# Holding back late weight and memory loads until the first conv chain has ended, in a hybrid decoder step

### What does this kernel compute?

```python
h = rmsnorm(x, g_norm)
bg_a, cg_a, v_a, z_a, a_b, g_b, z_b, q_x, z_x = split(h @ w_in)     # (2048,1024) @ (1024,3200)
out_a = bg_a * dwconv3(cg_a * v_a) * silu(z_a)
u_b   = a_b * sigmoid(g_b)
out_b = silu(layernorm(dwconv31(u_b))) * silu(z_b)
m     = rmsnorm(mem, g_mem)                                          # (256,1024)
k, v  = m @ w_mem_k, m @ w_mem_v                                     # (1024,256) each
out_x = cross_attn(q_x, k, v) * silu(z_x)
y     = rmsnorm(x + concat(out_a, out_b, out_x) @ w_out, g_final)
```

### What was edited?

Column group 5 of `w_in`, `w_out`, the memory tiles and the memory weights are issued after the first block's conv in program order, and each of these transfers waits for a buffer `b_gate` that the last matmul of conv chain 0 writes. The helpers get a `gate` argument for that.

```diff
+        b_gate = Buf("gate")
...
-        def load_wkv():
+        def load_wkv(gate=()):
...
-                    dma("sp", stv, ..., writes=[bst])
+                    dma("sp", stv, ..., reads=list(gate), writes=[bst])
...
-                dma("pool", win[:, :, c0:c1], w_in_v[:, :, c0:c1], writes=[...],
+                dma("pool", win[:, :, c0:c1], w_in_v[:, :, c0:c1], reads=list(gate), writes=[...],
                     max_dma_last_dim=4096)
...
                     op("pe", lambda e, o=o, rhs=rhs, j=j, k=k: e.matmul(o, lhsT=dgb[:, j, k, :], rhs=rhs,
                                                                        start=(k == 0), stop=(k == 30)),
-                       reads=[b_dgb[j], c.b_ub[j]], writes=[bpc], inc=(k == 30))
+                       reads=[b_dgb[j], c.b_ub[j]], writes=[bpc] + ([c.gate] if (c.gate is not None and j == 0 and k == 30) else []),
+                       inc=(k == 30))
...
             prep_b(xh0, hT[1], b_hT[1], 0)
-            issue_win((5,))
-            load_wout()
...
                 if b == 0:
                     build_diag(1)
                     build_diag(2)
-                    mem_state["xh"] = prep_a(lambda tt: mem[tt * 128:(tt + 1) * 128, :], 2)
-                    load_wkv()
...
                 c.hook = hook_w
+                if b == 0:
+                    c.gate = b_gate
                 phase_B_conv(c)
+                if b == 0:
+                    issue_win((5,), gate=[b_gate])
+                    load_wout(gate=[b_gate])
+                    mem_state["xh"] = prep_a(lambda tt: mem[tt * 128:(tt + 1) * 128, :], 2,
+                                             prep_load(lambda tt: mem[tt * 128:(tt + 1) * 128, :], 2, gate=[b_gate]))
+                    load_wkv(gate=[b_gate])
```

More of the change, by code:

```diff
@@ L379, in load_wkv @@
                     stv = st[:].rearrange("p (k c) -> p k c", c=256)
-                    dma("sp", stv, wsrc[half * 512:(half + 1) * 512, :].rearrange("(k p) c -> p k c", p=128), writes=[bst])
+                    dma("sp", stv, wsrc[half * 512:(half + 1) * 512, :].rearrange("(k p) c -> p k c", p=128), reads=list(gate), writes=[bst])
                     for k4 in range(4):
@@ L394, in _build, with issue_win @@
         w_in_v = w_in.rearrange("(k p) c -> p k c", p=128)
-        def issue_win(groups):
+        def issue_win(groups, gate=()):
             for gi in groups:
                 c0, c1, subs = WIN_GROUPS[gi]
-                dma("pool", win[:, :, c0:c1], w_in_v[:, :, c0:c1], writes=[b_win[(gi, kc)] for kc in range(8)],
+                dma("pool", win[:, :, c0:c1], w_in_v[:, :, c0:c1], reads=list(gate), writes=[b_win[(gi, kc)] for kc in range(8)],
                     max_dma_last_dim=4096)
@@ L415, in win_group, with load_wout, prep_load @@
             raise ValueError(col)
-        def load_wout():
-            dma("pool", wout[:, :, :], w_out.rearrange("(k p) c -> p k c", p=128), writes=list(b_wout), max_dma_last_dim=4096)
-        def prep_load(src_rows, ntile):
+        def load_wout(gate=()):
+            dma("pool", wout[:, :, :], w_out.rearrange("(k p) c -> p k c", p=128), reads=list(gate), writes=list(b_wout),
+                max_dma_last_dim=4096)
+        def prep_load(src_rows, ntile, gate=()):
             xts = []
@@ L423, in prep_load @@
                 xt, bxt = xpool.get()
-                dma("sp", xt[:], src_rows(tt), writes=[bxt])
+                dma("sp", xt[:], src_rows(tt), reads=list(gate), writes=[bxt])
                 xts.append((xt, bxt))
@@ L492, in new_ctx @@
             c.hook = lambda: None
+            c.gate = None
             return c
```

### What does the profiler show before the change?

One profiled execution on the slowest core, in us unless ns is written; L12 is line 12 of the kernel. 1 busy time (PEld: TensorE's weight loads), 2 busy tenths in 40 slices (PEclk: granted clock), 3 DMA queues, 4 the chain that ended last, 5 costly groups with the idle time before them and its releaser, 6 DMA issues.

```text
span 539.2 us, 6999 instructions; the slowest of 8 cores (528.8 to 539.2 us)
## 1 busy us (share of the span) xinstructions
PE 425.6 (79%) x2665; PEld 213.2 (40%) x2665; DVE 259.1 (48%) x488; ACT 184.7 (34%) x316; POOL 66.9 (12%) x137
## 2 busy tenths in 40 slices
PE   0289843968896985889897995899878999999791
PEld 0234311444345942534352443444343444445240
DVE  0338725665296431212662863105556640266675
ACT  2235210125823332714046136513263432312621
POOL 3603200101013000300000122001000300000013
PEclk9989875996997998699897999899899999999896
DMA  8999995133015004450100065420200280100013
GB/s 193 230 194 162 210 193 116 40 106 130 1 35 199 3 13 163 141 172 1 58 21 0 1 226 184 136 79 2 78 1 0 97 290 5 44 1 0 0 40 156
DMA packets 27290, 50.17 MB, mean 93 GB/s; under 512 B 1939, under 2 KB 19147, under 8 KB 27242
## 3 DMA queue, kind: packets, MB, share of 16 engines
q1 hardware_dynamic: 17066, 30.48, 18.2%
q0 software_dynamic: 10048, 18.73, 16.2%
q10 hardware_dynamic: 144, 0.52, 0.6%
HBM read 48.65 MB, written 10.27 MB: 109 GB/s over the span
## 4 chain that ended last, share of the span: by engine, by line
PE 58%; DVE 14%; DMA 11%; ACT 9%; issue 3%; SPq 3%; POOL 1%; POOLq 0%; DVEq 0%; ACTq 0%
PE pb L468 27%; PE pb L542 13%; PE pb L856 10%; DMA xq<-w_mem_v 4%; DMA xq<-g_mem 3%; SPq L134 3%; DMA xq<-xp 3%; ACT sc L612 2%; DVE sc L716 2%; DVE sc L610 2%; PE pb L454 1%; DVE sc L608 1%; PE pb L705 1%; PE pb L1023 1%; DVE outT L615 1%
## 5 line engine op out<-in xcount | busy, mean ns | idle before, releaser
L468 PE MATMUL pb<-hT,win 128*128 128x512 bf16 x800 | 186.2, 391 | 19.0 <-DVE win L407 16.4
L468 PEld LDWEIGHTS pb<-hT,win 128*128 128x128 bf16 x800 | 78.6, 100 | 116.3 <-DVE win L407 24.7
L542 PE MATMUL pb<-ubuf,dgb 128*128 128x512 bf16 x372 | 86.1, 391 | 3.4 <-DVE dgb L892 2.5
L856 PE MATMUL pb<-wout,outT 128*128 128x512 bf16 x256 | 56.4, 379 | 2.9 <-DVE outT L720 2.9
L542 PEld LDWEIGHTS pb<-ubuf,dgb 128*128 128x128 bf16 x372 | 36.5, 100 | 49.0 <-issue 5.1
L551 DVE CAST sb<-sc 128x512 bf16<-128x512 f32 (+1 forms) x15 | 5.6, 385 | 82.4 <-ACT sb L549 82.4
L716 DVE RECIPROCAL sc<-pb 128x512 f32<-128x512 f32 x8 | 26.8, 3354 | 30.1 <-PE pb L709 30.1
L869 ACT ACTIVATE sb<-xq 128x1024 bf16<-128x1024 f32 x17 | 18.0, 1057 | 64.2 <-DVE xq L865 64.2
L856 PEld LDWEIGHTS pb<-wout,outT 128*128 128x128 bf16 x256 | 24.7, 98 | 34.0 <-DVE outT L720 5.3
L546 ACT ACTIVATE sc<-pb,bcb 128x512 f32<-128x512 f32 (+1 forms) x15 | 9.3, 622 | 70.3 <-PE pb L542 70.3
L624 ACT ACTIVATE sc<-pb 128x512 f32<-128x512 f32 (+1 forms) x15 | 8.0, 533 | 55.3 <-PE pb L468 54.6
(11 more groups left out here) (143 smaller groups left out, 495.7 us busy)
## 6 DMA issues: line engine op xcount, KB each, us to landing
xq<-xp SPq DMA_DIRECT2D x32, 512.0 KB
yp<-xq POOLq DMA_DIRECT2D x16, 512.0 KB, 3.1
xq<-ck SPq DMA_DIRECT2D x16, 256.0 KB
xq<-cv SPq DMA_DIRECT2D x16, 256.0 KB
win<-w_in POOLq DMA_DIRECT2D x2, 1536.0 KB, 39.1
win<-w_in POOLq DMA_DIRECT2D x3, 768.0 KB, 33.9
wout<-w_out POOLq DMA_DIRECT2D x1, 2048.0 KB, 68.4
win<-w_in POOLq DMA_DIRECT2D x1, 1024.0 KB, 54.5
```

The costliest lines, as they stand in the source:

```text
L468: op("pe", lambda e, pb=pb, kc=kc: e.matmul(pb[0:M, 0:nt], lhsT=win[:, kc, col:col + M], rhs=hTb[:, kc, 0:nt], start=(kc == 0), stop=(kc = ...
L542: op("pe", lambda e, o=o, rhs=rhs, j=j, k=k: e.matmul(o, lhsT=dgb[:, j, k, :], rhs=rhs, start=(k == 0), stop=(k == 30)), reads=[b_dgb[j], ...
L856: op("pe", lambda e, pb=pb, kc=kc, tt=tt, half=half: e.matmul(pb[:, 0:512], lhsT=oT[:, kc, tt * 128:(tt + 1) * 128], rhs=wout[:, kc, half ...
```

### How long did it take before?

| what | before |
|---|---|
| time, median of 2 runs | 561.71 us (539.01 and 584.4) |
| time of the profiled execution | 540.99 us |
| its span, slowest core (core 1) | 539.2 us |
| spans of the eight cores | 528.8 to 539.2 us |
| busy: PE, DVE, ACT, POOL | 79%, 48%, 34%, 12% |
| DMA packets | 50.17 MB |
| issue of `wout` on GpSimd | 23.04 us, lands 68.4 us later |
| issue of the second memory tile, the last memory weight tile on SyncE | 50.5 us, 62.89 us |

### What was expected?

The prediction took transfers and VectorE's fixed order, not TensorE, to bound the first prompt block. From 540 us, a 2.7 us gain in scaling start and perhaps 0.5 us from less contention gave about 537 us, range 531 to 544.

### Did it help?

Slower: a run takes 1.1% more time than it did.

| | before | with the change |
|---|---|---|
| time, median | 540.09 us (10 runs) | 544.95 us (11 runs) |
| ratio, 95% interval | | 1.0109 [1.0080, 1.0138] |
| span of the slowest core (core 1 in both) | 539.2 us | 544.5 us |
| VectorE starts scaling column groups 3 and 4 | 89.22 us | 94.52 us |

The change made the kernel 1.1% slower. Some runs of before, and of the first kernel under Experiments, were disturbed; the ratios leave them out, so they are not the quotients of the medians. The bytes are the same, 50.17 MB. The helpers grew, so line 468 of before is 470 now, 542 is 545, 407 is 408, 372 is 373, 443 is 445 and 551 is 555.

What follows compares the result with a forecast made beforehand.

Steps and rivals of the forecast that it cites:

- That transfers and VectorE's order bound this stage, not TensorE: First prompt block, after the conv chains: transfers and VectorE's fixed order set the next projection's start, with TensorE idle 16.42 us.
- That the sixth load waits for the first memory tile to be normalised, and is issued near 77.5 us: Five-tile staging pool, six tiles wanted: the sixth load waits for that normalisation, behind conv evictions and two GpSimd issues.
- That this tile gets 92 GB/s and lands near 85 us: Last memory-weight load, against late weights just released: 0.5 MB at 92 GB/s is 5.7 us, with latency landing near 85.
- the forecast gain: VectorE's scaling of the gate weights: starts near 86.5 instead of 89.22 us, a gain of 2.7 us.
- The prediction's own counter-case: Sixth tile drains only with the 3 MB beside it, at 193 GB/s from 75 to 93 us with casts; kernel 545 us.
- That the casts take 1.5 us and the copies (1.09 us before) leave the way: VectorE before scaling: casts take 1.5 us more, and the copies (1.09 us) now come before them.
- That less traffic before 50 us is worth 0.5 us: Start of the first prompt block: less contention before 50 us may give 0.5 us.
- That the late weights come early enough for their readers: Column group 5 of w_in and w_out: land near 92 us, well before they are used.

Runs made afterwards that it cites:

- the first kernel under Experiments: The change with its GpSimd half undone: column group 5 and w_out issued early and without a gate, the rest as in the change; ratio 1.0034 to before.

### Why was the prediction wrong?

The main cause: with the change, the last memory-weight tile (the sixth tile, 0.5 MB) is loaded at the same time as the 3 MB of late weights (column group 5 of `w_in` and `w_out`), and takes 17.4 us from its issue at 75.63 us to its casts at 93.08 us. VectorE scales column groups 3 and 4, which TensorE needs next, only after those casts, so scaling starts at 94.52 us instead of 89.22 us, and the kernel takes 544.95 us against 540.09 (ratio 1.0109 [1.0080, 1.0138]). Two runs show it. With the late weights held until the casts were done, the tile was there before its casts came up, and the kernel took 535.66 us (0.9884). With that tile loaded early into an unused buffer, and the late weights left where the change puts them, it took 535.23 us (0.9886). The time follows the start of the scaling over these kernels:

| kernel | scaling starts | against before | time | ratio to before |
|---|---|---|---|---|
| before | 89.22 us | | 540.09 us | |
| the change | 94.52 us | +5.3 us | 544.95 us | 1.0109 |
| only SyncE's loads held | 91.51 us | +2.3 us | about 543.8 us (from the ratio) | 1.0034 |
| late weights after the casts | 84.46 us | -4.8 us | 535.66 us | 0.9884 |
| sixth tile loaded elsewhere | 82.22 us | -7.0 us | 535.23 us | 0.9886 |
| only the late weights held | 74.47 us | -14.8 us | 525.99 us | 0.9723 |

The last four stand beside a before of 541.93 us; the starts are read on the slowest core of each profile. On the median of the eight cores the start moved by +5.0, +3.4, -3.7, -4.6 and -14.5 us, in the order of the table.

- **That transfers and VectorE's order bound this stage, not TensorE: right.** TensorE stood idle 16.42 us before the change and 23.69 us with it, both ended by the scaling.
- **That the sixth load waits for the first memory tile to be normalised, and is issued near 77.5 us: right.** It was issued at 75.63 us, since the conv ended 2.0 us sooner, at 71.3 us. The pool of five staging tiles held it 20 us behind the others (the fifth was issued at 55.03 us): the first memory tile was normalised at 74.79 us.
- **That this tile gets 92 GB/s and lands near 85 us: this step failed.** The term was put at 7.5 us and measured 17.4 us; those 9.9 us turn the forecast gain into the loss, since the load was issued 1.9 us sooner than forecast. The 92 GB/s were the mean of SyncE's queue over 33 us before the change, and a lone tile behind 3 MB just released got less, in two ways. Its first packet started 4.8 us after its issue, against 1.2 us in the run that held the late weights back until after the casts; what it waited for isn't shown. From then on the two queues moved nearly equal numbers of packets (700 and 761 from 81 to 93 us), but most of the late weights' packets hold 2 KB and the tile's 1 KB, so SyncE's queue got 63 GB/s. At that rate 0.5 MB takes about 8 us; the tile's last packet started at 92.4 us, and it shared the queue with small state loads issued behind it. The profile before the change had this rate too: from 72 to 80 us SyncE's queue moved 525 packets against 529, at 65 GB/s, while from 58 to 69 us, against packets of mostly 1 KB, it moved 96 GB/s (1050 against 1052); the mean of 92 GB/s mixes such stretches. The prediction's own counter-case, that the tile drains only with the 3 MB beside it, by 93 us and for 545 us, came out in its landing and its time; the 3 MB themselves landed later still, near 101 us. The Trainium skill, page "DMA: Bandwidth & Descriptors", section "Queues, rings and completion order", says that each DMA engine takes turns between the queues packet by packet; if the profile's packets are the page's, the trace agrees, with the numbers of packets just given.
- **That the casts take 1.5 us and the copies (1.09 us before) leave the way: right.** 1.52 us, and the copies ran at 60 to 73 us.
- **That less traffic before 50 us is worth 0.5 us: too small, and lost.** The first conv chain started 2.8 us sooner (45.81 against 48.61 us) and the last ended 2.0 us sooner; TensorE waited longer for it afterwards.
- **That the late weights come early enough for their readers: right.** They landed near 101 us (72.83 us and 28.3 us to landing) instead of the forecast 92. The matmuls with `w_out` start at 154.8 us; TensorE waited 2.7 us in all among them, for VectorE, the same as before. Held back further still, behind the casts, they cost nothing either.

The change's two halves pull apart, which the prediction did not see: it summed both into one stage. Holding only the late weights makes room for the memory weights, which then land and are cast under the conv: 525.99 us (0.9723 [0.9681, 0.9765]), TensorE's idle 2.45 us. Holding SyncE's loads as well takes that back. The gate itself held the first memory-weight tile by only 2.7 us (issued at 53.86 instead of 51.15 us); the last came 12.7 us later (75.63 instead of 62.89 us), because the normalisation that frees its staging tile now stands behind the conv. No run has the gate without the new place in program order, so the share of each isn't shown. One part of the loss is the collision; worked out from the ratios, 1.0109 less 0.9884 or 0.9886 is 2.2%, about 12 us. The other is that normalisation and casts, behind the conv in VectorE's order, run from 75 to 83 us instead of 62 to 71 us: 0.9884 less 0.9723 is 1.6%, about 9 us. Holding only SyncE's loads gains nothing (1.0034 [1.0001, 1.0067]): the forecast for that run, 531 to 537 us, took the late weights to be mostly in by then, but from 46 to 56 us they moved 1.57 MB with SyncE's loads held and 1.51 MB before the change. They weren't done when the loads were let go, and VectorE waited 8.1 us in all for three of the four weight tiles.

### What carries over to other kernels?

Hold back only what nobody needs soon. A transfer in front of a busy engine's fixed order should get the freed bandwidth, not share the gate. When loads go through a small pool, find the one that must wait for a buffer to come free, and look at what is released just before it: its price is what it gets beside that (here a first packet after 4.8 us, then 63 GB/s), not its size over the mean rate of its queue. Before taking a queue's mean rate for a forecast, split the window by what ran beside it.

### What did the runs show of the hardware?

- A lone load of 0.5 MB took about 3.5 us with the engines to itself (slices up to 404 GB/s) and 17.4 us beside 3 MB of converting loads (fp32 to bf16) from GpSimd's queue: its first packet started 1.2 us after the issue alone, 4.8 us after it beside them.
- While both queues were loading, SyncE's and GpSimd's moved nearly equal numbers of packets, not of bytes: 1050 and 1052 from 58 to 69 us before the change (1.06 and 1.15 MB, packets mostly of 1 KB in both), 525 and 529 from 72 to 80 us (0.52 and 1.06 MB, mostly 1 KB beside 2 KB).
- The length of TensorE's idle does not by itself say how fast it starts again. The first 32 matmuls took 8.78 us after 16.42 us of idle before (mean granted clock 0.84), 9.95 us after 23.69 us with the change (0.71), and 8.78 us (0.83) against 9.41 us (0.78) after idles of 12.28 and 12.22 us in the two runs that broke the collision. The clock stands at its lower level, 1.2 GHz, through most of the idle (0.55 of full speed in the change). With the change that adds 1.2 us to the late start. The windows from 71.3 to 95 us and from 95 to 104.9 us of the change show it (length, then busy time of the five engines, granted clock, DMA share, GB/s):

```profile
71.30:95.00 23.70, 0.01 (x1) 0.02 (x1) 7.90 (x21) 3.34 (x6) 3.89 (x7) 0.55 0.97 154
95.00:104.90 9.90, 9.90 (x37) 3.88 (x38) 7.75 (x21) 1.20 (x2) 0.00 (x0) 0.71 0.37 85
```
